# Gates and K_b/V_b ahead of the last kv unit, compression MLP between the first attention doubles, compressed branch third

**Profile.** How to read it: one execution, slowest core, us unless ns; L and a number is a source line. 1 busy time by engine, 2 the same in 40 slices (tenths; PEclk the granted TensorE clock), 3 DMA queues, 4 the chain that set the end, 5 groups by cost and what they waited for, 6 DMA issues and landing times.

```text
span 664.4 us, 6114 instructions; the slowest of 8 cores (656.4 to 664.4 us)
## 1 busy us (share of the span) xinstructions
PE 525.4 (79%) x2528; PEld 254.4 (38%) x2528; DVE 137.6 (21%) x277; ACT 119.6 (18%) x235; POOL 14.5 (2%) x28
## 2 busy tenths in 40 slices
PE   3799999999997799999998666666666666665663
PEld 2678886866686335543332111111111111111111
DVE  2665642165312734420000000000000000000002
ACT  4444231211224635421000000000000100000001
POOL 0000000000202300000000000000000000000000
PEclk9899999999999699999999999999999999999999
DMA  7999976688999999699999999999999999999991
GB/s 207 341 322 270 246 229 196 222 270 239 296 334 336 345 306 312 237 312 345 342 340 342 321 344 334 351 341 334 346 342 339 340 343 336 342 338 341 346 337 74
DMA packets 31960, 203.32 MB, mean 306 GB/s; under 512 B 3595, under 2 KB 4875, under 8 KB 9788
## 3 DMA queue, kind: packets, MB, share of 16 engines
q1 hardware_dynamic: 29756, 199.99, 90.3%
q10 hardware_dynamic: 2176, 2.94, 2.2%
HBM read 202.34 MB, written 2.67 MB: 309 GB/s over the span
## 4 chain that ended last, share of the span: by engine, by line
DMA 50%; PE 45%; POOL 1%; DVE 1%; ACT 1%; issue 0%; SPq 0%; DVEq 0%
PE bank L1108 43%; DMA raw_prob<-w_ff 10%; DMA raw<-w_ff 10%; DMA raw_x<-w_down 5%; DMA raw<-w_down 5%; DMA raw_block<-w_down 5%; DMA raw_prob<-w_down 5%; DMA raw_kv_c<-w_down 5%; DMA bias<-bias_scratch 2%; DMA raw<-w_kv 2%; PE bank L1254 2%; POOL bias L653 1%; DMA raw<-x_t 1%; ACT prob L708 0%; DVE w_lo L882 0%
## 5 line engine op out<-in xcount | busy, mean ns | idle before, releaser
L1108 PE MATMUL bank<-x_lo,w_hi 128*128 128x512 f32 (+1 forms) x224 | 86.5, 386 | 13.7 <-DVE w_lo L916 10.4
L1108 PE MATMUL bank<-raw,x_g 128*64 128x512 f32 x320 | 74.6, 600 | 25.9 <-DMA raw<-w_ff 25.9
L1108 PE MATMUL bank<-x_hi,w_lo 128*128 128x512 f32 (+1 forms) x224 | 84.9, 379 | 0.0
L1108 PE MATMUL bank<-x_hi,w_hi 128*128 128x512 f32 (+1 forms) x224 | 84.7, 378 | 0.0
L1108 PE MATMUL bank<-raw,h_act 128*64 128x512 f32 x160 | 38.7, 605 | 23.1 <-DMA raw<-w_down 23.1
L1108 PEld LDWEIGHTS bank<-x_lo,w_hi 128*128 128x128 f32 x224 | 43.1, 192 | 26.2 <-DVE w_lo L916 10.9
L1080 DVE TENSOR_TENSOR h_act<-silu,bank 128x256 f32<-128x256 f32 x11 | 4.6, 421 | 223.1 <-ACT silu L846 223.1
L1108 PEld LDWEIGHTS bank<-raw,x_g 128*64 128x64 f32 x320 | 20.8, 136 | 76.1 <-DMA raw<-w_ff 43.7
L1108 PEld LDWEIGHTS bank<-x_hi,w_lo 128*128 128x128 f32 x224 | 43.1, 192 | 7.9 <-issue 0.2
L1108 PEld LDWEIGHTS bank<-x_hi,w_hi 128*128 128x128 f32 x224 | 42.9, 192 | 8.0
L882 DVE TENSOR_TENSOR w_lo<-raw,w_hi 128x1536 fp32r<-128x1536 f32 (+1 forms) x14 | 23.5, 1681 | 53.0 <-ACT w_hi L671 53.0
(11 more groups left out here) (184 smaller groups left out, 505.0 us busy)
## 6 DMA issues: line engine op xcount, KB each, us to landing
raw<-w_ff SPq DMA_DIRECT2D x40, 1024.0 KB, 33.5
raw<-w_down SPq DMA_DIRECT2D x20, 1024.0 KB, 33.9
raw<-w_q SPq DMA_DIRECT2D x14, 1024.0 KB, 11.9
raw_prob<-w_ff SPq DMA_DIRECT2D x13, 1024.0 KB, 33.5
raw<-w_out SPq DMA_DIRECT2D x10, 1024.0 KB, 16.9
raw<-w_kv SPq DMA_DIRECT2D x12, 768.0 KB, 15.2
raw_v<-w_ff SPq DMA_DIRECT2D x8, 1024.0 KB, 30.0
raw_x<-w_ff SPq DMA_DIRECT2D x8, 1024.0 KB, 32.2
```

What stands on the lines that cost most here:

```text
L1108: return nc.tensor.matmul(dst, lhs, rhs, start=start, stop=stop, skip_group_check=True)
```

**Starting point.**

- time, median of 3 runs: 665.25 us
- profiled execution: time / span of the slowest core: 666.2 / 664.4 us
- TensorE busy: 525.4 us (79%)
- VectorE / ScalarE busy: 137.6 / 119.6 us
- moved by DMA: 203.32 MB, mean 306 GB/s
- chain that ended last: DMA 50%, PE 45%

**Reference program.**

```python
def compress(kv, pos_emb, w1, w2):
    ...
    return jax.nn.gelu(flat @ w1) @ w2
...
kc = compress(k_c, pos_k, ck1, ck2)
vc = compress(v_c, pos_v, cv1, cv2)
...
o = gblk[..., 0:1] * o_c + gblk[..., 1:2] * o_s + gblk[..., 2:3] * o_w
...
x = x + jnp.concatenate([o_a, o_b], axis=-1) @ w_out[layer]
h = rms_norm(x, norm_ffn[layer])
x = x + (jax.nn.silu(h @ w_gate[layer]) * (h @ w_up[layer])) @ w_down[layer]
```

**Patch.** The gate unit and the evacuation of K_b and V_b move ahead of the last kv unit; the evacuation of two tiles of that unit starts column by column through a new semaphore. The second layer of the compression MLP goes between attention steps 0, 1 and 2, and the branches of a group run selected, window, compressed. Some tiles and PSUM banks move so that their lives don't overlap.

```diff
@@ -91,7 +91,7 @@
 N_SWA = 2 * (QUADS - NSA_QUADS)
 SWA_PAIRS = 2
 GROUPS = [(k, pair) for k in range(len(PAIRS)) for pair in range(2)]
-DOUBLES = [(k, branch, pair) for k, pair in GROUPS for branch in ("b" if k < SWA_PAIRS else "scw")]
+DOUBLES = [(k, branch, pair) for k, pair in GROUPS for branch in ("b" if k < SWA_PAIRS else "swc")]
 N_DOUBLES = len(DOUBLES)
 N_ITEMS = 2 * N_DOUBLES
 GROUP_OF = [GROUPS.index((k, pair)) for k, _, pair in DOUBLES]
@@ -175,19 +175,19 @@
     steps.extend([("kv_out", n) for n in (V_S, V_S + 1, K_W)])
     for part in range(4, 8):
         unit("q", 1, part)
+    unit("gate", 0)
+    steps.extend([("kv_out", K_B), ("gate_scale", 0), ("turn_v", 0), ("turn_v", 1), ("kv_out", V_B), ("q_scale", 1)])
     unit("kv", 3, 3)
-    steps.extend([("q_scale", 1), ("kv_out", K_B), ("turn_v", 0), ("kv_out", V_B), ("turn_v", 1), ("q_turn", 1),
-                  ("hidden", 0), ("kv_out", K_W + 1), ("kv_out", V_W), ("turn_v", 2),
-                  ("kv_out", V_W + 1)])
-    unit("gate", 0)
-    steps.extend([("gate_scale", 0), ("turn_v", 3), ("hidden", 1), ("gate_fold", 0), ("turn_v", 4),
-                  ("turn_hidden", 0), ("compressed", 0), ("turn_hidden", 1), ("compressed", 1)])
-
+    steps.extend([("q_turn", 1), ("turn_v", 2), ("kv_out", K_W + 1), ("gate_fold", 0), ("kv_out", V_W), ("turn_v", 3),
+                  ("hidden", 0), ("kv_out", V_W + 1), ("turn_v", 4), ("hidden", 1), ("turn_hidden", 0)])
+
+    between = {0: [("compressed", 0), ("turn_hidden", 1)], 1: [("compressed", 1)]}
     todo = list(range(KT))
     x = 0
     while todo:
         if x < ATT_STEPS:
             steps.append(("attend", x))
+        steps.extend(between.get(x, []))
         u = todo[0]
         if x > LAST_Y[u // 2] + END_LAG or x >= ATT_STEPS:
             unit("out", todo.pop(0))
@@ -428,8 +428,8 @@
         prob_t = place("prob_t", [P, 4, SEQ], MASKS_AT + UNIT)
         PROB_AT = X_AT + 3 * X_SIZE
         prob = place("prob", [P, PROBS, SEQ], PROB_AT)
-        hidden = place("hidden", [P, 2, CMP_HIDDEN], PROB_AT)
-        hid_t = place("hid_t", [P, 2, 2, ROWS_C], PROB_AT + SEQ)
+        hidden = place("hidden", [P, 2, CMP_HIDDEN], MASKS_AT + 1536)
+        hid_t = place("hid_t", [P, 2, 2, ROWS_C], PROB_AT + PROBS * SEQ + 408)
         for i, at in enumerate(PROB_PLACES):
             raw_extra[at] = place(f"raw_prob{i}", [P, UNIT], MASKS_AT + UNIT * i)
         assert N_ITEMS <= 40 and X_AT + 4 * X_SIZE <= 57048 and PROBS * SEQ <= X_SIZE
@@ -484,9 +484,9 @@
 
         TABLE_COLS = [(0, BANK, 6, 0), (BANK, TAB_NSA, 7, 0), (TAB_NSA, TAB, 7, P)]
         V_BANK = [6, 7, 6, 7, 2]
-        Q_BANK, Q_TURN_BANK, GATE_BANK, RSTD_BANK = [5, 5], [5, 5], 1, 5
+        Q_BANK, Q_TURN_BANK, GATE_BANK, RSTD_BANK = [5, 5], [5, 5], 0, 5
         HIDDEN_BANK = [0, 5]
-        TURN_BANK = [4, 3]
+        TURN_BANK = [4, 4]
         SCORE_BANK, PROB_BANK, VALUE_BANK, OUT_BANK = [0, 1], [2, 3], [6, 7], [4, 5]
         X2_TURN_BANK, X2_SUM_BANK = [6, 7], 0
         FF_BANK, ROWS_BANK = [2, 3], [4, 5]
@@ -541,6 +541,7 @@
 
         FIRST_PIECES = [(tiles, slice(KV_GROUP * P * tiles[0], KV_GROUP * P * (tiles[-1] + 1)))
                         for tiles in (range(0, 1), range(1, 2), range(2, 4))]
+        last_tiles = sem("last_tiles")
         hi_done, lo_done, unit_done = (sem(n) for n in ("hi_done", "lo_done", "unit_done"))
         kv_scaled, kv_biased = sem("kv_scaled"), sem("kv_biased")
         v_turned, v_copied = sem("v_turned"), sem("v_copied")
@@ -576,7 +577,7 @@
                      V_PLACES[1]: [(kv_scaled, KV_TILES), (v_turned, len(V_TILES))],
                      **{at: [(hidden_done, 4)] for at in BLOCK_PLACES},
                      **{at: [(valued, N_DOUBLES)] for at in PROB_PLACES[1:3]},
-                     PROB_PLACES[3]: [(unit_done, UNIT_AT["out", KT - 1] + 1)], BIAS_B_PLACE: [(masked, N_SWA)]}
+                     PROB_PLACES[3]: [(unit_done, UNIT_AT["out", KT - 1] + 1)], BIAS_B_PLACE: [(masked, N_SWA), (hid_turned, 2)]}
 
         def freed(load):
 
@@ -999,7 +1000,11 @@
                     nc.vector.tensor_copy(rstd_bc[:, :], v_t[:, 1, :]).then_inc(rstd_spread, 1)
                     nc.vector.tensor_copy(kb_t[:, 0:OWN], v_t[:, 1, OWN_TOKENS]).then_inc(rstd_reversed, 1)
                 elif step == "kv_out":
-                    dve.wait_ge(unit_done, KV_LAST_UNIT[n])
+                    if n in (K_W + 1, V_W):
+
+                        dve.wait_ge(last_tiles, n - K_W)
+                    else:
+                        dve.wait_ge(unit_done, KV_LAST_UNIT[n])
                     if n == 0:
                         dve.wait_ge(tab_saved, 16)
                         dve.wait_ge(rstd_spread, 1)
@@ -1137,6 +1142,8 @@
                     mm(dst[:, :], wh[:, i, cs], x_lo[part][:, i, :], k == 0, False)
                     mm(dst[:, :], wl[:, i, cs], x_hi[part][:, i, :], False, False)
                     done = mm(dst[:, :], wh[:, i, cs], x_hi[part][:, i, :], False, k == KT - 1)
+                    if g == 3 and k == KT - 1 and c < 2:
+                        done.then_inc(last_tiles, 1)
                 done.then_inc(unit_done, 1)
 
             def b_unit(w, part):
@@ -1176,7 +1183,7 @@
                 done.then_inc(unit_done, 1)
 
             def gate_unit(w, _):
-                pe.wait_ge(kv_scaled, KV_RANK[K_W + 1])
+                pe.wait_ge(kv_scaled, KV_RANK[K_W])
                 row_unit(w, banks[GATE_BANK], lambda i: own[:, i, :], True, True)
 
             def wide_unit(w, lhs, dsts, first, last, half_done):
@@ -1231,8 +1238,11 @@
                     pe.wait_ge(q_made, 2)
 
                     pe.wait_ge(v_copied, len(V_TILES))
+                    pe.wait_ge(gelu_done, 1)
+                    pe.wait_ge(gates_made, 1)
+                elif branch == "c" and y == DOUBLES.index((k, branch, pair)) and k == SWA_PAIRS and pair == 0:
+
                     pe.wait_ge(cmp_copied, 2)
-                    pe.wait_ge(gates_made, 1)
                 for side in range(2):
                     rows, q = slice(HEAD_DIM * side, HEAD_DIM * (side + 1)), PAIRS[k][side]
                     keys = {"s": lambda: k_t[rows, 0, q // 2, :], "w": lambda: k_t[rows, 1, q // 2, :],
@@ -1339,7 +1349,10 @@
                         done.then_inc(hidden_done, 1)
                 elif step == "turn_hidden":
                     pe.wait_ge(gelu_done, n + 1)
-                    pe.wait_ge(kv_scaled, KV_RANK[V_B if n == 0 else V_W + 1])
+                    if n == 0:
+                        pe.wait_ge(kv_scaled, KV_RANK[V_B])
+                    else:
+                        pe.wait_ge(cmp_copied, 1)
                     for k in range(2):
                         done = nc.tensor.transpose(banks[TURN_BANK[n]][:, ROWS_C * k:ROWS_C * (k + 1)],
                                                    hidden[0:ROWS_C, n, P * k:P * (k + 1)], ident[0:ROWS_C, 0:ROWS_C])
```

**Effect.** Change in run time: +0.39%.

The changed kernel is a little slower: the ratio to the kernel before is 1.0039, 95% interval 1.0022 to 1.0056, which is about 2.6 us of 665. Medians over 20 runs of each were 670.0 and 667.62 us; these medians and the highest times (706.95 and 705.47) hold executions in which some cores ran at a lower clock, and the ratio leaves them out. The profiled execution had a span of 668.1 us (664.4 before), TensorE was busy 531.3 us (525.4), and the same 203.32 MB moved at a mean of 304 GB/s (306).

The account below looks back on a forecast made before the run. The prediction took the kernel to be bound by its weight stream from about 345 us; of 3.8 us earlier first scores, 1.5 to perhaps 3 remained, 2.5 reaching the end: 665.25 minus 2.5 is 662.7 us, range 658.5 to 667.

Parts of the forecast that it names:

- The end follows the weight stream, and TensorE's time before 345 us counts only through it: From about 345 us: 1 MB weight loads bound the kernel; earlier TensorE gains reach the end only if the stream gains.
- 5.6 us: Weight stream, 260 to 280 us: idle 1.5 and 4.1 us, the most an earlier attention can give back there.
- The first attention scores come near 211.5 us, 3.8 us earlier: TensorE before attention: from kv unit's end near 193.9, turns and fold 2.5, hidden products 7.07 each; scores started at 215.29 before.
- The second and third doubles follow more slowly, so that only 1.5 us of the 3.8 are left: First doubles: hidden turn waits behind ScalarE's exponentials; third scores about 217 against 218.41, 1.5 us gained, perhaps 3.
- Bias loads start some 3 us later, and the first doubles don't need them: Attention bias loads: some 3 us later, as the first hidden product is; the four sliding-window doubles don't need them.
- Putting the compressed branch third moves no work: Branch order within attention groups: putting the compressed branch third moves no work; no size given.
- 2.5 us reach the end, that is 0.9962: Whole kernel: the gain fits in the stream's idle 5.6 us, so 665.25 minus 2.5 is 662.7 us.

**Why the prediction was wrong.**

The main cause: on TensorE the transpose (turn) of V_w, the values of the window branch, stands ahead of the first product of the compression MLP (hidden 0), while VectorE, which walks its list in order, copies V_w out of PSUM only after the turned queries, the keys K_w and the whole gate chain, which the change moved there. TensorE stood still for 6.2 us (0.13 us of work between 195 and 200 us) and was then granted half its clock (0.50 in 200 to 205 us). The kernel took 1.0039 of the time before (1.0022 to 1.0056). With K_w and V_w evacuated first and all else as changed it took 0.9979 (0.9956 to 1.0002), and with only the gate chain moved behind V_w 0.9985 (0.9961 to 1.0009).

- **The end follows the weight stream, and TensorE's time before 345 us counts only through it.** Right as far as the runs show. TensorE reached the weight-bound part at 349.08 instead of 344.62 us, 4.5 us late, and the ratio says 2.6 us. The stream's idle time in 240 to 290 us, on the mean of the eight cores of each profiled execution, puts the kernels in the order of their times: 4.2 us with K_w and V_w evacuated first (0.9979), 4.9 with the gate chain alone moved (0.9985), 6.3 before the change, 7.1 in the changed kernel (1.0039), 8.2 with the old branch order (1.0072), 10.6 with the MLP's second layer back ahead of attention (1.0103). Other executions of the kernels with 4.9 and 8.2 showed 4.0 and 8.6, so neighbours are not told apart. It gives the order and not the size: 0.8 us more idle time stand beside 2.6 us, and where the rest lies is open. The forecast took 5.6 us, the idle time of 260 to 280 us, for the most that could be regained; with 240 to 260 us it was 6.7 on that core.
- **The first attention scores come near 211.5 us, 3.8 us earlier.** This is the step that failed. The sum added only TensorE's own durations: kv unit, query turn, value turns, fold, two hidden products (its terms as written give 211.0, not 211.5, which changes nothing here). It assumed the value turn of V_w to be ready because a new semaphore lets VectorE start on V_w's column before the unit ends. But the query turn stands ahead of it on VectorE and waits for TensorE to finish that unit, so the semaphore could not act; and the gate chain stands ahead as well: sum, table load and exponential on ScalarE, reciprocal and copies, 3.8 us. The first scores came at 219.91, 4.6 us later than before. With the two evacuations put first they came 17.5 us after the query turn instead of 25.8; from the changed kernel's query turn at 194.16 that is 211.7, close to the time forecast. Of the difference of 8.2 us, 6.2 are the wait and 1.8 the clock behind it.
- **The clock.** The prediction had no term for it. After the 6.2 us wait the granted clock was 0.50 in 200 to 205 us, which is the lower of its levels, 1.2 GHz, and the 16 products of the first half of hidden 0 took 5.43 us instead of 3.62: 1.8 us, and 1.8 to 2.6 us over the eight cores. With a wait of 2.4 us, where only the gate fold was moved, they took 3.62 on most cores. The Trainium skill, "TensorE: Matmul & The Clock Gate", section "What's actually happening", says that the default state is throttled and that activity releases it. The trace agrees: 0.50 after 5 us with 0.13 us of work, and 1.00 again in 210 to 215 us after the products had run. The clock fell a second time where attention starts, before the change (0.55 in 220 to 230 us) as after it (0.65), and no run separates what that costs.
- **The second and third doubles follow more slowly, so that only 1.5 us of the 3.8 are left.** The mechanism and its size were right. In the changed kernel the second double's scores came 4.1 us after the first (1.6 before), behind ScalarE's table load and exponentials. With the evacuations first, the lead over the kernel before is 4.4 us at the first scores and 2.1 at the third double's; these are means of the eight cores, counted from the query turn, with the 1.5 us off by which the change puts that turn later. That interleaving pays was right too: with the MLP's second layer back ahead of attention the kernel took 1.0103 (1.0063 to 1.0142).
- **Bias loads start some 3 us later, and the first doubles don't need them.** Missed in size, and only half right on the doubles, though neither made the slowdown. The first load was issued 1.9 us earlier (194.80 against 196.69) and the second, held behind the first half of hidden 0, 7.5 us later (208.0 against 200.5); the stream's share stayed at 0.95 or more up to 240 us, so no loss is seen from it. The first doubles don't read these loads, but VectorE ran slower while GpSimd added the masks to them. With the evacuations first, so that the doubles start beside the masks, two of VectorE's steps took 1.04 and 0.92 us instead of 0.15 and 0.32, and this came to 2.2 us on the mean of the cores; the forecast had no term for that.
- **Putting the compressed branch third moves no work.** With the old order the changed kernel took 1.0072 (1.0040 to 1.0104), so the new order is not what made the kernel slower; a gain of 0.3% by it is possible and not shown, as the intervals overlap.
- **2.5 us reach the end, that is 0.9962.** The sign was wrong, by the failed step. The 2.5 us were chosen between 1.5 and 3 and not worked out. With K_w and V_w evacuated first the kernel took 0.9979; the interval holds 0.9962 and, barely, no gain at all (1.0002), so whether the planned gain is there, and its size, stay open.

The table load inside the gate chain deserves a look. In the changed kernel ScalarE ended a bias at 196.84, loaded from 196.86 to 198.14 and ran the exponential at 198.15. The Trainium skill, "ScalarE: Activation LUTs", section "What ACT_TABLE_LOAD costs", gives 1283 ns for the load, which the trace confirms (1.28 us), and about 2.66 us for a whole switch with the drain; here the whole switch took 1.31 us, and the measurement decides.

**What to carry to other kernels.**

When a step is moved earlier on one engine, write down for each of its inputs the list of the engine that makes it, and read what stands ahead of it there: an in-order engine makes a ready tile as late as the slowest step before it, and a finer semaphore helps only if the consumer reaches its wait in time. A chain that goes from engine to engine and back (a fold, an exponential with a table load, a reciprocal) belongs behind the short evacuations that TensorE waits for; moving just that one step was worth 0.5% here. And count a long wait of TensorE with its echo: 6.2 us of waiting brought 1.8 us more at half clock. Look also at what else runs where a step is moved to: doubles that start sooner can run beside another engine's long steps and be slowed by them.

**What was not expected of the hardware.**

The stream hid the wait where it happened and showed it 40 us later. Its share was 1.00 while TensorE stood still at 195 to 201 us and while a load was held at the head of the queue to about 208 us; it fell to 0.82 and 0.74 in 240 to 260 us, when buffers came free late.

Between a wait of 2.4 us and one of 6.2 us before the same products the granted clock behaved differently: on the slowest cores 3.62 us for 16 products after the first and 5.43 us after the second, where all eight cores took 5.38 to 6.18. The short wait is not always free: in each of two executions of that kernel one core of eight took longer for them (5.30 and 4.66 us).

VectorE ran slower beside GpSimd, where no semaphore joined the two. With K_w and V_w evacuated first, a sum of 128x1 elements (the total behind the exponentials) took 1.04 us beside GpSimd's mask steps and ended at 217.66, where one of them ended (near 217.6); it took 0.15 us when GpSimd was done. In the changed kernel, where the doubles come later, no such step was stretched on any core. That GpSimd is the cause is read from these times and not shown by a run, as none moved its steps.
